# GLA output gate taken by heads, half of it inside the scan, with the residual kept in HBM

**Profiler page.** How to read it: one execution, slowest core, us unless ns; L and a number is a source line. 1 busy time by engine, 2 the same in 40 slices (tenths; PEclk the granted TensorE clock), 3 DMA queues, 4 the chain that set the end, 5 groups by cost and what they waited for, 6 DMA issues and landing times.

```text
span 2534.6 us, 31442 instructions
## 1 busy us (share of the span) xinstructions
PE 2394.8 (94%) x12615; PEld 1921.6 (76%) x12615; DVE 1277.2 (50%) x2559; ACT 1016.1 (40%) x1841; POOL 368.0 (15%) x429
## 2 busy tenths in 40 slices
PE   7999999999999999999999999899999989899767
PEld 6767777877777867777887877688778878788546
DVE  4464665543343445466443433623666665452584
ACT  3344323432232344433342332443555553373662
POOL 1012000100001112100100001500333343001230
PEclk9999999999999999999999999899999999999889
DMA  4222222334433222222233334221000103122001
GB/s 160 76 67 76 70 88 91 103 115 150 150 117 116 80 88 71 68 71 91 101 124 134 133 133 153 78 72 36 19 19 1 35 18 114 38 91 74 28 9 50
DMA packets 104865, 209.38 MB, mean 83 GB/s; under 512 B 11225, under 2 KB 18280, under 8 KB 104592
## 3 DMA queue, kind: packets, MB, share of 16 engines
q1 hardware_dynamic: 92736, 168.31, 20.0%
q0 software_dynamic: 11984, 39.06, 4.7%
HBM read 205.21 MB, written 2.15 MB: 82 GB/s over the span
## 4 chain that ended last, share of the span: by engine, by line
PE 81%; DVE 10%; ACT 5%; issue 2%; POOL 1%; DMA 1%; SPq 0%; DVEq 0%; ACTq 0%; POOLq 0%
PE ps L740 23%; PE ps L742 22%; PE ps L741 22%; DVE w_lo L713 2%; PE ps L2613 2%; PE ps L2634 2%; PE ps L2037 1%; PE ps L2485 1%; PE ps L1319 1%; ACT w_hi L702 1%; PE ps L1341 1%; PE ps L1692 1%; PE ps L1329 1%; PE ps L910 1%; ACT gla_Qt L3255 1%
## 5 line engine op out<-in xcount | busy, mean ns | idle before, releaser
L713 DVE TENSOR_TENSOR w_lo<-w_stage,w_hi 128x1024 fp32r<-128x1024 f32 (+4 forms) x328 | 376.2, 1189 | 533.5 <-ACT w_hi L702 531.3
L702 ACT ACTIVATE w_hi<-w_stage 128x1024 fp32r<-128x1024 f32 (+4 forms) x328 | 313.4, 1004 | 449.3 <-PE ps L742 449.3
L740 PE MATMUL ps<-hx_hi,w_hi 128*128 128x512 f32 (+2 forms) x1080 | 427.1, 395 | 2.8 <-DVE hx_lo L875 2.8
L741 PE MATMUL ps<-hx_lo,w_hi 128*128 128x512 f32 (+2 forms) x1080 | 415.2, 384 | 0.0
L742 PE MATMUL ps<-hx_hi,w_lo 128*128 128x512 f32 (+2 forms) x1080 | 414.9, 384 | 0.0
L740 PEld LDWEIGHTS ps<-hx_hi,w_hi 128*128 128x128 f32 (+1 forms) x1080 | 201.7, 187 | 59.3 <-issue 18.9
L742 PEld LDWEIGHTS ps<-hx_hi,w_lo 128*128 128x128 f32 (+1 forms) x1080 | 201.8, 187 | 42.7
L741 PEld LDWEIGHTS ps<-hx_lo,w_hi 128*128 128x128 f32 (+1 forms) x1080 | 202.0, 187 | 40.7 <-issue 1.4
L740 PE MATMUL ps<-w_hi,hx_hi 128*128 128x512 f32 (+1 forms) x512 | 206.2, 403 | 4.9 <-DVE hx_lo L1039 4.9
L740 PE MATMUL ps<-w_hi,hidden_hi 128*128 128x512 f32 x512 | 202.9, 396 | 0.0
L742 PE MATMUL ps<-w_hi,hidden_lo 128*128 128x512 f32 x512 | 200.1, 391 | 0.0
(11 more groups left out here) (474 smaller groups left out, 4210.0 us busy)
## 6 DMA issues: line engine op xcount, KB each, us to landing
w_stage<-in_w_ff SPq DMA_DIRECT2D x64, 1024.0 KB, 5.3
w_stage<-in_w_in SPq DMA_DIRECT2D x44, 1024.0 KB, 5.0
ada_stage<-in_ada_w POOLq DMA_DIRECT2D x24, 1024.0 KB, 5.6
w_stage<-in_gla_w_in SPq DMA_DIRECT2D x12, 1024.0 KB, 5.1
w_stage<-in_w_out SPq DMA_DIRECT2D x8, 1024.0 KB, 5.1
w_stage<-in_mla_w_in SPq DMA_DIRECT2D x6, 1024.0 KB, 5.3
w_stage<-in_w_proj_att SPq DMA_DIRECT2D x4, 1024.0 KB, 5.0
w_stage<-in_w_proj_mlstm SPq DMA_DIRECT2D x4, 1024.0 KB, 5.1
```

The lines of the kernel that those rows point to most:

```text
L702: q.e.activation(hi[:, k, :], self.staged(i)[:, k, :], ACT.Copy).then_inc(*S.w_hi.of(part))
L713: q.e.tensor_tensor(lo[:, k, :], self.staged(i)[:, k, :], hi[:, k, :].bitcast(F32), ALU.subtract).then_inc(*S.w_lo.of(part))
L740: e.matmul(out, a[0], b[0], start=start, stop=False)
L741: e.matmul(out, a[0], b[1], start=False, stop=False)
```

**Old kernel.**

| what | value |
|---|---|
| time, median of 3 | 2533.86 us (2530.51 to 2534.94) |
| profiled execution: its own time, its span | 2536.46 us, 2534.6 us |
| granted TensorE clock over the span | 0.981 |
| busy TensorE, VectorE, ScalarE, GpSimd | 2394.8, 1277.2, 1016.1, 368.0 us |
| context states with the gate | about 2312 to 2365 us |
| scan | about 2366 to 2464 us |
| output, residual and last norm | about 2464 us to the end |

**Task.**

```python
def gla_chunk_scan(q, k, v, g, s0):
    ...
    def step(s, inp):
        qc, kc, vc, gc = inp
        bc = jnp.cumsum(gc, axis=2)
        o_inter = jnp.einsum('bhcd,bhde->bhce', qc * jnp.exp(bc), s)
        diff = bc[:, :, :, None, :] - bc[:, :, None, :, :]
        decay = jnp.exp(jnp.where(causal[:, :, None], diff, -jnp.inf))
        a = jnp.einsum('bhid,bhijd->bhij', qc, kc[:, :, None, :, :] * decay)
        o = o_inter + jnp.einsum('bhij,bhje->bhie', a, vc)
        blast = bc[:, :, -1:, :]
        s_new = jnp.exp(blast[:, :, 0, :])[..., None] * s + jnp.einsum('bhcd,bhce->bhde', kc * jnp.exp(blast - bc), vc)
        return s_new, o
    ...
def gla_mixer(hc, hx, w_in, w_gf, b_gf, w_gb, b_gb, o_norm_g, w_out):
    ...
    qc, kc, vc, gfc, gbc, gatec = project(hc)
    qx, kx, vx, gfx, gbx, gatex = project(hx)
    oc, sf, sb = gla_bidirectional(qc, kc, vc, gfc, gbc, s0, s0)
    ox, _, _ = gla_bidirectional(qx, kx, vx, gfx, gbx, sf, sb)

    def out(o, gate):
        b, n = gate.shape[:2]
        o = rms_norm_2(o.astype(gate.dtype), o_norm_g).reshape(b, n, GLA_DV)
        return (o * jax.nn.silu(gate)) @ w_out
...
        x = x + gx * yx
...
    return rms_norm_2(x, final_g)
```

**Patch.** The gate's weights are taken as four units, one for each head (256 columns, all 8 blocks of the inner dimension), in place of two groups of 512 columns in two halves each. Heads 0 and 1 are computed beside the context's states, one tile after every two context steps; heads 2 and 3 become eight extra steps of the scan, at the places 6, 16, 26, 40, 60, 84, 108 and 132 of its order, with ScalarE copying each tile out of PSUM. Since the layer input must now stay readable in the scan, the scan's tiles move: its output lies where the residual was, its operands where the context's values, keys and decays were. The residual is stored to HBM ahead of that and loaded again, over the layer input, after the gate's last product. The Silu of the gate moves behind ScalarE's last exponential of the scan. Places where only `self.x` becomes `self.x_again` or an index changes are left out of the diff.

```diff
@@ -571,16 +572,16 @@
         self.etot = place("gla_total_decay", [P, 2, GH * T])
         self.ref = place("gla_reference", [P, 2, GH * T, GC // GB])
-        self.at = self.hx_at
-        self.o = place("gla_o", [P, XT, DM])
-        spare = self.gv[:, XT:T, :].rearrange("p t n -> p (t n)").rearrange("p (a h n) -> p a h n", a=4, h=GH)
-        self.A = [[place(f"gla_A{h}", [P, P])[:, :], spare[:, 0, h, :]] for h in range(GH)]
-        self.Qh = [[place(f"gla_Qh{h}", [P, P])[:, :], spare[:, 1, h, :]] for h in range(GH)]
-        self.Qt = [place(f"gla_Qt{h}", [P, 4, P]) for h in range(GH)]
-        self.Kt = [place(f"gla_Kt{h}", [P, P]) for h in range(GH)]
+        self.o = self.view("gla_o", [P, XT, DM], self.x_at)
+        self.x_again = self.view("x_again", [P, XT, DM], self.hx_at)
+        spare = self.gv[:, XT:T, :].rearrange("p t n -> p (t n)").rearrange("p (h b n) -> p h b n", h=GH, b=GC // GB)
+        self.Qt = [spare[:, h, :, :] for h in range(GH)]
+        self.A = [[self.cum[0][:, h, XT + i, 0:P] for i in range(2)] for h in range(GH)]
+        self.Qh = [[self.cum[1][:, h, XT + i, 0:P] for i in range(2)] for h in range(GH)]
+        self.Kt = [self.gk[:, h, SEQ:SEQ + P] for h in range(GH)]
         for h in range(GH):
-            self.Kd[h].append(spare[:, 2, h, :])
-        assert self.at <= self.base
+            self.Kd[h].append(self.gk[:, h, SEQ + P:SEQ + 2 * P])
         self.at = end
         self.final_row = place("final_gain_row", [P, DM])
@@ -596,6 +597,7 @@
         self.S = Signals(nc, ctx)
         self.ps = ctx.enter_context(nc.psum_tensor("ps", [P, 8, 512], F32))
         self.mod_rows = nc.dram_tensor("modulation_rows", (DEPTH, 2, 3 * DM), F32, kind="Internal").ap()
+        self.x_kept = nc.dram_tensor("residual_kept", (SEQ, DM), F32, kind="Internal").ap()
         self.plan = sum((self.layer_plan(l) for l in range(DEPTH)), []) + self.second_plan()
         self.unit_at = {name: i for i, (name, _, _, _) in enumerate(self.plan)}
         self.ukv_slot = self.unit_at["ukv.0"]
@@ -655,8 +657,8 @@
         plan += self.units("gla_v1", w, 1536)
         plan += self.units("gla_k", w, 512)
         plan += self.units("gla_q", w, 0)
-        for g in range(2):
-            plan += self.units(f"gla_g{g}", w, 2048 + 512 * g)
+        for h in range(GH):
+            plan += self.units(f"gla_g{h}", w, 2048 + GDV * h, GDV, per=8)
         for g in range(2):
             plan += self.units(f"gla_o{g}", ins["gla_w_out_2"][0], 512 * g)
         return plan
@@ -679,6 +681,10 @@
         for i, (_, src, _, _) in enumerate(self.plan):
             if i >= 2:
                 q.wait_ge(self.S.w_lo, i - 2)
+            if i == self.unit_at["gla_k.1"]:
+                self.sp_keep_x(q)
+            if i == self.unit_at["gla_o1.0"]:
+                self.sp_take_x(q)
             staged = self.staged(i)
             if len(src.shape) == 4:
                 staged = staged.rearrange("p k (r n) -> p k r n", r=GH)
@@ -686,6 +692,21 @@
                     q.e.dma_start(staged[:, k, :, :], src[:, k, :, :]).then_inc(*self.S.w_load.together(i))
             else:
                 q.e.dma_start(staged, src).then_inc(*self.S.w_load.of(i))
+    def sp_keep_x(self, q):
+        S = self.S
+        for t in range(XT):
+            q.wait_ge(S.added, ("mla", 1, t))
+            q.e.dma_start(self.x_kept[t * P:(t + 1) * P, :], self.x[:, t, :]).then_inc(*S.out_store.of(("kept", t)))
+    def sp_take_x(self, q):
+        S = self.S
+        q.wait_ge(S.product, ("unit", self.unit_at[f"gla_g{GH - 1}"]))
+        for t in self.LATE:
+            q.wait_ge(S.out_store, ("kept", t))
+            q.e.dma_start(self.x_again[:, t, :], self.x_kept[t * P:(t + 1) * P, :]).then_inc(*S.setup_load.of(("again", t)))
     def act_split(self, q):
         S, i = self.S, self.hi_made
@@ -2859,7 +2880,10 @@
         bank["v"] = [v0, turn.take(T)]
         bank["k"], bank["q"] = turn.take(8), turn.take(4)
         self.scan = []
-        for h, step, n in self.scan_order():
+        for at, (h, step, n) in enumerate(self.scan_order()):
+            if at in self.GATE_IN_SCAN:
+                self.scan.append((*self.GATE_IN_SCAN[at], turn.take()[0]))
+                self.scan[-1] = (self.scan[-1][0], "gate", *self.scan[-1][1:])
             self.scan.append((h, step, n, turn.take()[0] if step in ("turn", "inner", "out", "state") else None))
     SPANS = ((0, SEQ), (SEQ, CTX))
@@ -3134,24 +3158,44 @@
                 self.dve_state(q, d, h, ch, 6 + s % 2, None if n == 0 else XT + n - 1 if d == 0 else XT + CT - n)
             yield
+    GATE_BESIDE_CONTEXT = [(h, t) for h in range(2) for t in range(XT)]
+    GATE_IN_SCAN = {at: (h, t) for at, (h, t) in zip((6, 16, 26, 40, 60, 84, 108, 132), [(h, t) for h in range(2, GH) for t in range(XT)])}
+    def pe_gate_tile(self, q, h, t, b):
+        S, (i, kn, hi, lo), tok = self.S, self.weights(f"gla_g{h}"), slice(t * P, (t + 1) * P)
+        q.wait_ge(S.w_lo, i)
+        self.pe_bank(q, b)
+        for k in range(kn):
+            last = self.mm3(q.e, self.ps[:, b, 0:GDV], (self.hx.hi[:, k, tok], self.hx.lo[:, k, tok]), (hi[:, k, :], lo[:, k, :]),
+                            k == 0, k == kn - 1)
+        last.then_inc(*S.product.of((("gla_g", h), t, True)))
+        if t == XT - 1:
+            S.product.also(("unit", i))
+        self.full[b] = [(S.gla_gate, (h, t))]
+    def act_gate_tile(self, q, h, t, b):
+        if t == 0:
+            self.act_split(q)
+        q.wait_ge(*self.made(("gla_g", h), t))
+        q.e.activation(self.g_gate[:, t, h * GDV:(h + 1) * GDV], self.ps[:, b, 0:GDV], ACT.Copy).then_inc(*self.S.gla_gate.of((h, t)))
+    def dve_gate_tile(self, q, h, t):
+        if t == 0:
+            self.dve_split(q)
     def pe_gla_gate(self, q):
-        S = self.S
-        for g in range(2):
-            yield from self.pe_tokens(q, ("gla_g", g), self.halves(f"gla_g{g}"), self.second_tokens()[0:XT], 512, range(XT),
-                                      lambda t, g=g: [(S.gla_gate, (g, t))])
+        for h, t in self.GATE_BESIDE_CONTEXT:
+            yield self.pe_gate_tile(q, h, t, t)
     def act_gla_gate(self, q):
-        for g in range(2):
-            yield from self.act_units(q, self.halves(f"gla_g{g}"), XT)
+        for h, t in self.GATE_BESIDE_CONTEXT:
+            yield self.act_gate_tile(q, h, t, t)
     def dve_gla_gate(self, q):
-        S = self.S
-        for g in range(2):
-            for end, t in self.dve_units(q, self.halves(f"gla_g{g}"), XT):
-                if end:
-                    q.wait_ge(*self.made(("gla_g", g), t))
-                    q.e.tensor_copy(self.g_gate[:, t, g * 512:(g + 1) * 512], self.ps[:, t, :]).then_inc(*S.gla_gate.of((g, t)))
-                yield
+        for h, t in self.GATE_BESIDE_CONTEXT:
+            yield self.dve_gate_tile(q, h, t)
@@ -3217,7 +3261,9 @@
         S = self.S
         for h, step, n, b in self.scan:
             d, ch, last = self.CHUNKS[n]
-            if step == "turn":
+            if step == "gate":
+                self.pe_gate_tile(q, h, n, b)
+            elif step == "turn":
                 self.pe_turn_keys(q, d, h, ch, self.kd_tile(h, n), b)
             elif step == "inner":
                 q.wait_ge(S.scan_operand, ("kt", h, n))
@@ -3247,10 +3293,12 @@
             cc, sh = self.cum[d][:, h, ch, :], 1 - d
             tcol = self.tot[:, d, h * T + ch:h * T + ch + 1]
             sign = inv if d == 0 else -inv
-            if step == "decay":
+            if step == "gate":
+                self.act_gate_tile(q, h, n, b)
+            elif step == "decay":
                 if n:
                     q.wait_ge(S.a_product, (h, n - 1))
-                q.wait_ge(S.product, ("unit", self.unit_at["gla_g1.1"]))
+                q.wait_ge(S.state_product, (GH - 1, 1, XT))
                 for i in range(GC // GB):
                     a = q.e.activation(self.Qt[h][:, i, :], cc[:, sh:sh + P], ACT.Exp, scale=sign, bias=self.ref[:, d, h * T + ch, i:i + 1])
                 a.then_inc(*S.scan_exp.of(("qt", h, n)))
@@ -3264,14 +3312,15 @@
                     q.e.activation(self.Qh[h][n % 2], cc[:, 1:P + 1], ACT.Exp, scale=inv).then_inc(*S.scan_exp.of(("qh", h, n)))
                 else:
                     q.e.activation(self.Qh[h][n % 2], cc[:, 0:P], ACT.Exp, scale=-inv, bias=tcol).then_inc(*S.scan_exp.of(("qh", h, n)))
+                if (h, n) == (GH - 1, len(self.CHUNKS) - 1):
+                    self.act_gate_silu(q)
             elif step == "keys":
                 self.kd_free(q, h, n)
                 self.act_decayed_keys(q, d, h, ch, self.kd_tile(h, n))
-                if (h, n) == (GH - 1, 0):
-                    self.act_gate_silu(q)
             elif step == "turn":
                 self.act_turn_keys(q, d, h, ch, self.kd_tile(h, n), b)
             elif step == "out" and d == 0:
+                q.wait_ge(S.out_store, ("kept", ch))
                 q.wait_ge(S.o_product, (h, n))
```

(26 more changed lines are left out.)

**Estimate beforehand.** The prediction took TensorE's work to bound the context's stretch and in-order handing between four engines to bound the scan. Its terms, -17 + 8 + 2 = -7 us, led to a stated 2526 us, range 2514 to 2540.

**Effect.** About level: a run takes 0.26% less time than it did.

The changed kernel takes 2525.66 us (median of 9, 2524.50 to 2528.84) against 2533.70 us before (median of 9): 8.0 us less, a ratio of 0.9974 with a 95% interval of 0.9964 to 0.9984. The profiled execution took 2528.84 us and has a span of 2527.1 us. It was the slowest of its nine, so a second profile of the same kernel, of an execution of 2526.51 us (span 2524.7 us), stands beside it where it matters.

What follows compares the result with a forecast made beforehand.

Steps and rivals of the forecast that it cites:

- The sum of -7 us: Over the last 222 us: first stretch -17, scan +8, delayed first gated tile +2, together -7 us.
- The context's stretch gets 17 us shorter: Stretch building context states, bound by TensorE: with only eight gate tiles left it takes 36 us instead of 53.
- The scan gets 8 us longer: Scan: eight gate tiles move in, 23 us of TensorE work, of which a third, 8 us, is exposed.
- a granted clock above 0.86: Scan: TensorE, kept busier, may be granted more than 0.86, as the first stretch had 1.00.
- ScalarE loses the Silu and its table loads in the scan: Scan: ScalarE is relieved of 3.89 us of Silu and two 1.28 us table loads, but takes splits and copies.
- The first gating comes about 2 us later: After the scan's last exponential: Silu and the root's table load delay the first gated tile by about 2 us.
- The residual lands in time: Scan: the residual's HBM stores and loads should land in time, since DMA is nearly idle.
- The strongest way to the other side, 2542 us,: Scan: tiles empty the ScalarE-TensorE pipeline, adding all 23 us plus 7 us of splits and copies; slower had chance 0.13.

**Why the prediction was right in its time, and where its terms were off.**

The main cause of the measured 8.0 us is the Silu's new place, behind ScalarE's last exponential of the scan. With that edit alone made in the kernel before, the time fell from 2533.76 to 2528.87 us, 4.9 us. The move of half of the gate into the scan, the part that looks largest in the diff, is worth about 2.7 us: the changed kernel took 2526.35 us, and with all sixteen tiles put back beside the context, on the same chip, 2529.06 us. The other parts are worth nothing that shows in the time: weights by heads, the moved scan tiles and the residual in HBM, together with the late Silu, took 2528.81 us, and the late Silu alone 2528.87 us. The split is not sharp: at 95% the late Silu is worth 3.3 to 8.1 us and the tiles' move 0.7 to 5.1 us. In the traces, the stretch from the end of the queries' product to the last norm gets 6.3 us shorter by the Silu and, from two profiles of either kernel, 0.2 to 3.5 us by the tiles. Nor are the two parts independent: the Silu reads the whole gate, so with half of the gate made in the scan it cannot stay at its old place near the scan's start.

That the forecast time came so near is in part luck. The scan's +8 us stood for two larger terms of opposite sign, and too little was counted as saved in the stretch ahead of it. The sum of -7 us, taken from 2533.86 us, also gives 2526.9 us and not the 2526 us that were stated.

**The context's stretch gets 17 us shorter: right in kind, too small.** The prediction had TensorE bound the stretch that builds the context's states, with eight gate tiles at 23 us and sixteen context steps at 12 us. It measured 33.5 us instead of 36, and 53.2 us before: 19.7 us saved. The context step was overpriced. Added one after another, the busy times of its transpose and its products gave 0.76 us; in the dense run they overlap, and one transpose starts 0.54 us after the last:

```profile
2337.49 0.27 PE L3080 MATMUL ps<-constant_columns,gla_Kd 128*128 128x128 f32 x1
2337.60 0.60 PE L3092 MATMUL ps<-gla_v,gla_Kd 128*128 128x256 f32 x2
2338.03 0.27 PE L3080 MATMUL ps<-constant_columns,gla_Kd 128*128 128x128 f32 x1
```

**The scan gets 8 us longer, since a third of the gate's 23 us is exposed: the sum was near, the terms were not.** The scan got 8.6 to 11.1 us longer. But this is the sum of two larger numbers. The Silu's leaving shortened the scan by 8.9 us (93.8 to 84.9 us, by the late Silu alone), and the tiles lengthened it by 17.4 to 20.3 us (84.6 and 85.0 us without them, 102.4 and 104.9 us with them, two profiles each). When 21 of the 24 products of each of these tiles were left out, 20 us of TensorE's work at 0.12 us each, the scan fell by 12.1 to 14.6 us. The larger figure is against a profile in which two tiles ran in part at a lower granted clock and the same products took about 23 us. So not a third but 60 to 64% of the products' time was exposed, by one profile without them, and some 5.5 us more came with the weight splits, the copies and the three products that were left. The prediction counted TensorE's 27.6 idle us of the scan as room. Most of it was not room: the heads' own steps stand behind the tile in TensorE's order, and the other engines then wait for those. With ScalarE's copy of each tile put eight steps later in its order, its 12.9 us of waits for the tiles turned into waits for the steps behind the tiles, and the time was 2524.33 us, at most 2 us less. The prediction also hoped for a granted clock above 0.86 with TensorE kept busier. The changed kernel's scan shows 0.90 and 0.93 in its two profiles, but the late Silu alone, with no tile in the scan, already shows 0.90.

**ScalarE loses the Silu and its table loads in the scan: right, undersized.** ScalarE's part is 1.28 + 3.89 + 1.28 = 6.45 us; the scan lost 8.9 us. Behind the Silu the steps were 6.6 us late. The gap of 6.10 us that it made on TensorE was followed by slower products, at a granted clock of 0.62 against 0.97 between the same steps with the late Silu: a pair of output products took 1.19 us instead of 0.67 us, and 0.9 us more were lost there. Another 1.5 us went some ten microseconds later, at 0.76 against 1.00; what brought that stretch is open. The Trainium skill's page "ScalarE: Activation LUTs", in "Rules for kernel authors", advises grouping functions by table set and doing all of one set before switching; the trace agrees, since the Silu behind the last exponential needs no load back to the exponential's set and one table load of 1.28 us less is made.

**The first gating comes about 2 us later: right.** From the scan's last exponential to the first product of its output with the gate it took 5.1 us before and 7.0 us in every kernel with the late Silu.

**The residual lands in time: right.** Its loads from HBM were issued some 64 us ahead of their first reader and landed in 5.4 us.

**The strongest way to the other side, 2542 us,** with all of the gate's 23 us and 7 us of splits and copies in the scan, came closer than its chance of 0.13 for a slower kernel suggests: 17.4 to 20.3 of those 30 us were really paid. It was held off by the Silu's 8.9 us, where it counted 6.5, and by the 19.7 us of the first stretch, where it counted 17.

**What to carry to other kernels.**

Idle time of an engine, summed over a stretch of many short dependent steps, need not be room for more of its work: a 2.9 us block put into an in-order queue delays what stands behind it, and here 60 to 64% of the moved products' time was paid again. Look for what stops all engines at once, such as a block of another function with its table loads in the middle of such steps; moving 6.45 us of it behind the steps gave 4.9 us, and moving 23 us of matrix products into them about 2.7 us. And when a change has several parts, run each alone before crediting the biggest one.

**What the runs showed of the hardware.**

A gap on TensorE cost more here than its own length. After ScalarE's Silu had kept TensorE idle for 6.10 us, the granted clock was 0.62 from 2382.4 to 2391.0 us, and a pair of products took 1.19 us instead of 0.67. The gate tiles show both levels of the clock. In the timeline of the second profile of the changed kernel, the first products of the scan's second tile start 0.21 us apart, behind ten microseconds in which TensorE was busy for 4.06 us; from 2357.9 us on the products of the same tile, and then those of the next, start 0.12 us apart.

```profile
2356.49 0.42 PE L762 MATMUL ps<-w_lo,hx_hi 128*128 128x256 f32 x1
2356.71 0.41 PE L763 MATMUL ps<-w_hi,hx_lo 128*128 128x256 f32 x1
...
2363.14 0.28 PE L761 MATMUL ps<-w_hi,hx_hi 128*128 128x256 f32 x1
2363.26 0.28 PE L762 MATMUL ps<-w_lo,hx_hi 128*128 128x256 f32 x1
```

The wider distance is that of the lower of the clock's two levels, 1.2 GHz, and the closer one that of the higher, 2.4 GHz. The Trainium skill's page "TensorE: Matmul & The Clock Gate", in "What's actually happening", says that the default state is throttled and that activity releases the throttle; the trace agrees with that, as the clock rose within the tile while TensorE was busy without a break.

One program's scan took 102.4 us in one execution and 104.9 us in another, by the granted clock at two places, where the steps fell 1.05 and 1.5 us behind. A single profile could therefore not tell apart kernels that differ by 2.7 us in their medians.
